# The second token group's first norm goes to ScalarE, with its transposes drained by feature chunk, and two gathered slots move ahead of the expert blocks

**Profiler page.** One profiled execution on the slowest core, in us unless ns is written; L12 is line 12 of the kernel. 1 busy time (PEld: TensorE's weight loads), 2 busy tenths in 40 slices (PEclk: granted clock), 3 DMA queues, 4 the chain that ended last, 5 costly groups with the idle time before them and its releaser, 6 DMA issues. The chain is left out here.

```text
span 1734.2 us, 19882 instructions
## 1 busy us (share of the span) xinstructions
PE 1654.7 (95%) x6994; PEld 1225.0 (71%) x6994; DVE 1166.4 (67%) x2590; ACT 381.7 (22%) x939; POOL 699.2 (40%) x603
## 2 busy tenths in 40 slices
PE   7999999999989998999899999999999999899997
PEld 6888888877756786878776666666666666566632
DVE  2352112878899687889978987775666666766675
ACT  1151123134301265645710002010000000000101
POOL 1000000224335457415765555554444545644642
PEclk9999999999889998999999999999999999999999
DMA  6634525866669979978999999999999999999996
GB/s 202 189 101 139 180 97 160 277 233 207 232 201 357 344 242 400 369 247 277 354 383 409 409 410 409 410 402 409 409 409 410 398 405 410 390 409 411 410 394 244
DMA packets 224338, 552.62 MB, mean 319 GB/s; under 512 B 15696, under 2 KB 112080, under 8 KB 223600
## 3 DMA queue, kind: packets, MB, share of 16 engines
q0 software_dynamic: 82944, 302.03, 45.4%
q1 hardware_dynamic: 118304, 237.69, 37.2%
q10 hardware_dynamic: 22992, 11.64, 2.3%
HBM read 534.22 MB, written 16.42 MB: 318 GB/s over the span
## 5 line engine op out<-in xcount | busy, mean ns | idle before, releaser
L830 POOL DMA_INDIRECT M<-in_u_tab,IDX x288 | 338.3, 1175 | 676.4 <-DVE PEER L1805 327.8
L837 POOL DMA_INDIRECT M<-in_v_tab,IDX x288 | 356.4, 1237 | 331.2 <-DVE X L1826 253.2
L1120 PE MATMUL PSB<-XN,M 128*128 128x256 f32 x2048 | 464.7, 381 | 7.9 <-ACT M L1342 6.1
L1120 PEld LDWEIGHTS PSB<-XN,M 128*128 128x128 f32 x2048 | 389.5, 191 | 108.2 <-issue 50.7
L1128 PE MATMUL PSB<-M,HST 128*128 128x512 f32 x1024 | 459.8, 594 | 5.3 <-DVE HST L1888 2.9
L1805 DVE CUSTOM_DVE_ANT_0 M<-M,XN 128x1024 f32<-128x1024 f32 x288 | 351.3, 1221 | 126.8 <-DMA M<-in_u_tab,IDX 115.2
L1826 DVE SCALAR_TENSOR_TENSOR X<-M,PEER,X 128x1024 f32<-128x1024 f32 x256 | 328.1, 1282 | 101.6 <-DMA M<-in_v_tab,IDX 87.6
L879 PE MATMUL PSB<-M 128*128 128x256 f32 (+1 forms) x1536 | 362.0, 396 | 6.0 <-DVE M L1436 5.3
L1128 PEld LDWEIGHTS PSB<-M,HST 128*128 128x128 f32 x1024 | 194.0, 190 | 208.9 <-issue 192.6
L879 PEld LDWEIGHTS PSB<-M 128*128 128x128 f32 x1536 | 292.8, 192 | 65.4 <-DVE M L1436 6.1
L886 PE MATMUL PSB<-M 128*128 128x256 f32 (+1 forms) x928 | 215.0, 392 | 5.7 <-DVE M L1436 3.8
(11 more groups left out here) (222 smaller groups left out, 1065.5 us busy)
## 6 DMA issues: line engine op xcount, KB each, us to landing
M<-in_u_blocks SPq DMA_DIRECT2D x128, 512.0 KB
M<-in_v_tab SPq DMA_DIRECT2D x128, 512.0 KB
M<-in_w_in SPq DMA_DIRECT2D x24, 1024.0 KB
M<-in_w_pq SPq DMA_DIRECT2D x16, 1024.0 KB
gate_spill<-M ACTq DMA_DIRECT2D x11, 1024.0 KB, 12.4
M<-gate_spill SPq DMA_DIRECT2D x16, 704.0 KB
M<-in_w_out SPq DMA_DIRECT2D x8, 1024.0 KB
M<-in_w_mq SPq DMA_DIRECT2D x8, 1024.0 KB
```

What stands on the lines that cost most here:

```text
L830: pool.indirect_dma_start(out=UA[:, s % RR, :], out_offset=None, in_=utab, in_offset=bass.IndirectOffsetOnAxis(ap=IDX[:, n:n + 1], axis=0) ...
L837: pool.indirect_dma_start(out=VA[:, s % RR, :], out_offset=None, in_=vtab, in_offset=bass.IndirectOffsetOnAxis(ap=IDX[:, n:n + 1], axis=0) ...
L1120: last = pe.matmul(PSB[:, 4 + b % 2, 0:2 * P], UBLK[:, b % SR, c, :], XN[:, 1:3, c * P:(c + 1) * P], start=(c == 0), stop=(c == DC - 1))
```

**Timings so far.**

| what | value |
|---|---|
| time, median of 3 runs | 1730.6 us (1730.06 to 1739.62) |
| span of the profiled execution | 1734.2 us |
| TensorE (PE) busy | 1654.7 us, 95% |
| VectorE (DVE) busy | 1166.4 us, 67% |
| GpSimd (POOL) busy | 699.2 us, 40% |
| ScalarE (ACT) busy | 381.7 us, 22% |
| HBM traffic over the span | 318 GB/s |

**Task.**

```python
h  = x + W_out[ concat( shortconv_group(xn), ssd_group(xn) ) ],  xn = RMSNorm(x)
h  = h + CrossAttn(RMSNorm(h), memory K/V)
h  = h + PEER(RMSNorm(h))

def rmsnorm(x, g):
    y = x * rsqrt(mean(x * x, axis=-1) + EPS)
    return y * g

# PEER, for each token and each of 8 heads: the 16 best of 128*128 experts
hid = gelu(einsum('td,thkd->thk', xb, u_tab[eidx]))
out = einsum('thk,thkd->td', gate * hid, v_tab[eidx])
```

**Modification.** For group 1's first norm, VectorE now computes only the reciprocal, and ScalarE scales the rows between the first `pq` projections of group 0. The transposes are ordered by feature chunk: one PSUM bank takes one chunk of 128 features of all three tiles, and ScalarE drains it with the norm's gain as the scale. The first projection of group 1 waits for the chunks one by one. The estimates of the greedy loop follow, and `G0_SLOTS` goes from 29 to 31.

```diff
-        s += [("turn", 0, t) for t in TG[1]] + i("x0", 0, 1, 2, 3) + ...
+        s += [("chunk", c) for c in range(DC)] + i("x0", 0, 1, 2, 3) + ...
@@
-        s += [("pq", g, m)]
+        s += [("pq", g, m)] + [("scale", t) for t in TG[1][m:m + 1] if g == 0]
@@
-G0_SLOTS = 29
+G0_SLOTS = 31
@@ def dve_us(x):
+    if x[0] == "norm" and x[1] == 0 and x[2] in TG[1]:
+        return 0.2
@@ def jobs_of(seg):
+    if k == "chunk":
+        return [(("xc", seg[1]), "A")]
@@ TensorE
+            def chunk(c):
+                b = open_job(("xc", c))
+                for k, t in enumerate(TG[1]):
+                    if c == 0:
+                        pe.wait_ge(first_scaled, k + 1)
+                    last = pe.transpose(b[:, loc(t)], XN[0:rows(t), t, c * P:(c + 1) * P], ident[0:rows(t), 0:rows(t)])
+                done(last)
@@             def in_(g, b, m):
+                if (g, b, m) == (1, FIRST_IN[1], 0):
+                    ps = open_job(("in", g, b, m))
+                    for c in range(DC):
+                        wait_drained(pe, ("xc", c))
+                        last = pe.matmul(ps[:, 0:NG[1]], w[:, c, 0:P], XTg[1][:, c, :], start=(c == 0), stop=(c == DC - 1))
+                    done(last)
+                    return
@@ ScalarE
+            def scale(t):
+                n, col = rows(t), ROOTS.index(("norm", 0, t))
+                act.wait_ge(inverted, TG[1].index(t) + 1)
+                act.activation(XN[0:n, t, :], X[0:n, t, :], ACT.Copy, scale=RS[0:n, col:col + 1]).then_inc(first_scaled, 1)
+            def chunk(c):
+                if c == 0:
+                    act.wait_ge(xd_done, 1)
+                drained(act.activation(XTg[1][:, c, :], begin(("xc", c))[:, 0:NG[1]], ACT.Copy, scale=SMT[:, SM_MIX + c:SM_MIX + c + 1]))
@@ VectorE             def norm(ph, t):
+                if (ph, g) == (0, 1):
+                    col = ROOTS.index(("norm", ph, t))
+                    dve.wait_ge(root_done, col + 1)
+                    dve.reciprocal(RS[0:n, col:col + 1], SS[0:n, col:col + 1]).then_inc(inverted, 1)
+                    return
@@             def turn(ph, t):
-                if (ph, t) == (0, TG[1][0]):
-                    dve.wait_ge(xd_done, 1)
```

More of the change, by code:

```diff
@@ L124, in dense @@
         cs = lambda *cc: [("cs", g, c) for c in cc]
-        s += [("turn", 0, t) for t in TG[1]] + i("x0", 0, 1, 2, 3) + [("keep", g, "x0")] + i("x1", 0) + cs(0) + i("x1", 1) + cs(1)
+        s += [("chunk", c) for c in range(DC)] + i("x0", 0, 1, 2, 3) + [("keep", g, "x0")] + i("x1", 0) + cs(0) + i("x1", 1) + cs(1)
         s += i("x1", 2) + cs(2) + i("x1", 3) + [("dt", g), ("keep", g, "x1")] + cs(3) + z[0:1] + cs(4) + z[1:2] + cs(5) + z[2:3] + cs(6)
@@ L157, in dense @@
     return s
-PE_US = {"const": 1.0, "turn": 1.3, "memn": 1.6, "in": 4.2, "q": 4.2, "pq": 4.2, "z": 3.8, "o": 3.8, "mo": 3.8, "kv": 3.8, "s1": 4, "s2": 6,
+PE_US = {"const": 1.0, "chunk": 0.45, "turn": 1.3, "memn": 1.6, "in": 4.2, "q": 4.2, "pq": 4.2, "z": 3.8, "o": 3.8, "mo": 3.8, "kv": 3.8, "s1": 4, "s2": 6,
          "s3": 8, "s4": 3, "a1": 7, "a2p": 1.5, "a2": 4.5, "sc": 0.9, "dt": 3, "tt": 0.4, "gb": 1.2}
@@ L376 @@
 ROOTS = [s for s in PLAN if s[0] in ("norm", "memr", "s4n", "leave")]
-SCALED = [s for s in ROOTS if s[0] != "leave"]
+SCALED = [s for s in ROOTS if s[0] != "leave" and s not in [("norm", 0, t) for t in TG[1]]]
 ROUTED = {s[1:3]: n for n, s in enumerate(x for x in PLAN if x[0] == "rt" and x[3] == 6)}
@@ L581, in build_program @@
         root_done, sq_done = sem("root_done"), sem("sq_done")
+        inverted, first_scaled = sem("inverted"), sem("first_scaled")
         xs_done = sem("xs_done")
@@ L902, in in_ @@
             def in_(g, b, m):
+                col = {"gc": 512, "v": 1024, "gb": 0, "x0": 2048, "x1": 2560}[b]
+                w = use_block("w_in", col + BW * (m // 2), g)
+                if (g, b, m) == (1, FIRST_IN[1], 0):
[5 more added lines that the diff above has]
+                    return
                 if (b, m) == (FIRST_IN[g], 0):
                     wait_drained(pe, ("xt", 0, TG[g][-1], 1))
-                col = {"gc": 512, "v": 1024, "gb": 0, "x0": 2048, "x1": 2560}[b]
-                w = use_block("w_in", col + BW * (m // 2), g)
                 feature_major(("in", g, b, m), w, m % 2, XTg[g], NG[g])
@@ L1139, in fold @@
                 last.then_inc(fold_done, 1)
-            does = {"const": const, "turn": turn, "memn": memn, "in": in_, "dt": dt, "z": z, "kv": kv,
+            does = {"const": const, "turn": turn, "chunk": chunk, "memn": memn, "in": in_, "dt": dt, "z": z, "kv": kv,
                     "s1": s1, "s2": s2, "s3": s3, "s4": s4, "o": o_, "q": q_, "a1": a1, "a2p": a2p, "a2": a2, "mo": mo,
@@ L1401, in _ @@
             act.activation(PSM[:, 0:1], EPSC[:, :], ACT.Sqrt)
-            does = {"norm": norm, "turn": turn, "memr": memr, "in": in_, "dt": dt, "cs": cs, "z": z, "kv": kv, "s1": s1, "s2": s2, "s4n": s4n,
+            does = {"norm": norm, "turn": turn, "scale": scale, "chunk": chunk, "memr": memr, "in": in_, "dt": dt, "cs": cs, "z": z, "kv": kv, "s1": s1, "s2": s2, "s4n": s4n,
                     "q": q_, "a1": a1, "a2p": a2p, "a2": a2, "pq": pq, "sc": sc,
```

**Estimate beforehand.** TensorE was taken to limit the kernel at the change, VectorE the gate stage, DMA and TensorE nearly equally the blocks. 1730.6 - 1.1 + 5.0 - 4.5 = 1730.0, slightly less for the scan: 1729.5 us predicted, range 1724 to 1735.5.

**Effect.**

| | before | after |
|---|---|---|
| median, 7 runs each | 1731.63 us (1730.06 to 1740.49) | 1747.14 us (1742.04 to 1748.98) |
| profiled span | 1734.2 us | 1746.3 us |
| VectorE busy | 1166.4 us | 1160.2 us |
| ScalarE busy | 381.7 us | 388.5 us |

A forecast was written before the change was run, and what follows sets the result against it.

The forecast's parts named there:

- The idle time at the first projection: Ahead of group 1's first input projection: most of TensorE's 1.12 us idle time goes, taken as -1.1 us.
- VectorE's freed time: Row scalings, drains and wait saved in a TensorE-limited stage: counted at nothing, perhaps a little gain in group 1's scan.
- The stage of the gates: Tile 2's gate batches, VectorE full: two slots at 1.22 + 1.28 us each lengthen the stage by 5.0 us.
- The blocks: Expert blocks, limited nearly equally by DMA and TensorE: four gathers fewer save 5.2 us of DMA time, some 4.5 us back.
- The prediction's rival: In the blocks: TensorE's own work limits, nothing is given back, total 1734.5 us, slower; no chance of its own given.
- The base: Whole kernel before the change: the sum starts from 1730.6 us.

The follow-up runs named there:

- the later comparison: Whole change, slots alone, norm alone and norm with old order, each against the kernel before on the same chip; whole change 1743.4 us against 1737.71, ratio 1.0037.

**Why the prediction was wrong.**

The main cause of the loss, 6.4 us by the ratio of 1.0037 (1.0022 to 1.0051) and 8.5 us by the first ratio of 1.0049, is not one cost but two that the change adds together, and neither is paid back. The norm's new place changes the order of VectorE's work, and TensorE's waits in the scan of the second token group rise by it from 12.3 to 16.0 us. The two slots lengthen the stage of tile 2's gates by 3.9 us, and from there to the end of the expert blocks nothing comes back. (A slot is one gathered row of each expert table per token, a dot product and a weighted add on VectorE.) Each part was run alone. The two slots alone gave 1.0014 (0.9998 to 1.0030), +2.4 us; the norm part alone gave 1.0009 (0.9991 to 1.0028), +1.6 us. Neither is told from zero by itself; the whole is. The steps below recur in the traces of the separate kernels.

**The idle time at the first projection: about 1 us was to go.** The idle time of 1.12 us did go, but the stretch from the last key scores to the projection grew from 8.21 to 8.85 us. The 24 transposes take 4.36 instead of 2.52 us. Ordered by chunk, every third one is of the 32-row tile, and the trace shows 0.17 us of issue time at each of these eight; before, the small ones came together at the end, with one such 0.17 us. The seven more make 1.2 of the 1.8 us. The sign of this term was wrong: +0.6 us in place of -1.1.

**VectorE's freed time: counted at nothing, or a little gain in the scan.** This step failed by more. Freed time is not left free here: the greedy loop fills it with routing pieces and gathered slots, by its own estimates. One routing piece and one dot product landed ahead of the scan step that TensorE waits for. Its wait at tile 2's scan products rose from 3.00 to 5.33 us, in all three traces with the new order. All of TensorE's waits between the first projection and the next transposes, without the 1.12 us ahead of that projection, rose from 12.3 to 16.0 us (summed from the timelines of the kernel before and the kernel after). With the norm on ScalarE but the estimates set so that the old order stays, the wait is 3.01 us, these waits are 12.0 us together, and the ratio is 0.9999 (0.9983 to 1.0015). So it is the new order that brings the waits. In time the two orders are 3.3 us apart, with a standard error of 1.5. ScalarE's work itself cost nothing that could be measured.

**The stage of the gates: 5.0 us longer.** This held in kind, at 3.9 us in each of the three traces with 31 slots (94.2 to 98.1). VectorE is the limit there: its busy time rises by as much, from 90.91 to 94.77 us. As far as one trace tells, at most 1.3 of the 3.9 us are the clock's: one trace with 29 slots and the same granted clock of 0.95 took 95.5 us. The Trainium skill, "Perfetto Trace Analysis", section "Optimization Strategy", notes that a kernel can have several regimes in which the most-contended engine changes. The traces here agree: VectorE 90.91 of 94.20 us in the gates, TensorE 807.47 of 821.28 in the blocks.

**The blocks: some 4.5 us were to come back.** Nothing came back that the traces can show. The blocks took 821.3, 817.4 and 816.5 us with 29 slots, and 818.4, 815.4 and 817.7 with 31: in three traces each, means of 818.4 and 817.2, so -1.2 us for two slots, with a scatter as large as the term. The short stage between the gates and the blocks took more instead, 29.3 us in the mean with 31 slots against 27.1 with 29, so that both stages together are 1.0 us longer. Larger steps show the limits. With 21 slots instead of 29 the blocks are 21.0 to 25.8 us longer, depending on which of the three traces with 29 slots is the base, so 2.6 to 3.2 us a slot, at or above its 2.6 us of DMA time. With 37 they are 11.1 to 15.9 us shorter, 1.4 to 2.0 a slot, and end at TensorE's own work (busy 803.51 of 805.40 us). That both limits act at 29 slots is read from this; two slots alone are too few to show it. The price of a slot in the gate stage rises too: 0.9 us each from 21 to 29, 1.9 from 29 to 31, and 2.7 from 31 to 37. That is why 21 slots (1.0100) and 37 slots (1.0039) are both slower than 29.

The sum in the prediction's own terms is 0.6 + 3.7 + 3.9 + 1.0 = 9.2 us, where the prediction had -1.1 + 0 + 5.0 - 4.5. The measured 6.4 us have an interval from 3.8 to 8.9, so the single traces show the signs and the sizes but don't close the account: some 3 us of their sum don't show in the medians. The prediction's rival, in which the blocks give nothing back, was right in direction; it stopped at 1734.5 us because it still counted 1.1 us of gain at the projection and no loss in the scan.

**The base.** The range was built around the 1730.6 us of three executions. In the 34 executions of the later comparison the kernel before had a median of 1737.71 us, above the range's upper end of 1735.5 without any change. So a part of the distance to 1747.14 us is not the change. TensorE's clock may be in it: in equal work ahead of the change the traced execution of the kernel after issued 10 products in 4 us where that of the kernel before issued 20. It was 2.3 us behind after the first 64 products and 4.0 us at the scan of tile 0. The Trainium skill, "TensorE: Matmul & The Clock Gate", section "What's actually happening", says that the array's default state is the throttled one and that activity releases it. The traces agree with that as far as they go, since the slow products are among the first after the start.

This slow start may not be chance. The first 64 products took 15.78 to 16.49 us in the traces of all four kernels with the norm on ScalarE, and 14.08 us in the other four, though the work there is the same. What links it to the change was not tried, and with one trace of each kernel it may still be luck. The kernel with the old order starts slowly too, and still measured 0.9999.

What stays open is how much of the whole change's loss comes through the clock. Its 11 executions in the second comparison had a mean granted clock of 0.9759, the 34 of the kernel before 0.9779. A straight fit over the 81 executions of the five kernels of that comparison puts 1.2 us on each 0.001. At equal clock it leaves +3.3 us for the whole, +2.0 for the norm alone, +1.1 for the slots alone and +0.2 for the old order, each with a standard error of about 0.9 us. Whether the added waits lower the clock, or the executions just met more of it, was not tried.

Also open is the stage between the gates and the first `vd` product, 4.9 us longer in the first two traces. TensorE waits there for one block of `u_tab` while the DMA engines are full: 0.8 us in the kernel before, 3.9 with the two slots alone, but also 3.7 with the norm alone at 29 slots, and 1.6 to 4.2 over all other kernels. The 64 products behind the wait took 14.2 to 14.4 us in four traces and 16.0 in the other four, at a lower granted clock. So the slots don't explain it alone, and no run shows what makes that block late.

**What to carry to other kernels.**

Time freed on an engine is worth what the schedule puts there. Where a greedy list fills it, compare the orders, and look at what now stands ahead of the steps on which the critical engine waits; a run with the old order held fixed separates the two. Before moving work out of a stage with two nearly equal limits, price it in the stage that receives it, and follow the relief through the stages behind: what one limit gives back can be cut off by the other. A dose several times larger, in both directions, shows the balance that two slots leave in the noise.

**What the runs showed of the hardware.**

Alternating between 128-row and 32-row transposes has a price: 16 large and 8 small ones took 2.52 us with the small ones last, and 4.36 us with a small one after every two large ones. The weight loads were idle for 0.17 us at the first small one of each row of them, once in the first case and eight times in the second. And TensorE can run the same first products at half the rate for 4 us in one trace and not in another (64 products in 14.08 us in four traces, in 15.78 to 16.49 in four), while the granted clock of the window reads 1.00 in both: the count of instructions in the window (10 against 20) showed it, the clock column didn't.
